# Adaptive-norm modulation slabs: 33 of 48 moved from TensorE matmuls to accumulating VectorE passes

**Trace summary.** One profiled execution on the slowest core, in us unless ns is written; L12 is line 12 of the kernel. 1 busy time (PEld: TensorE's weight loads), 2 busy tenths in 40 slices (PEclk: granted clock), 3 DMA queues, 4 the chain that ended last, 5 costly groups with the idle time before them and its releaser, 6 DMA issues.

```text
span 1994.2 us, 36918 instructions; the slowest of 8 cores (1977.7 to 1994.2 us)
## 1 busy us (share of the span) xinstructions
PE 1870.7 (94%) x13308; PEld 941.7 (47%) x13308; DVE 969.6 (49%) x1541; ACT 1092.4 (55%) x1612; POOL 316.5 (16%) x425
## 2 busy tenths in 40 slices
PE   1798999999999989999999999999999998899999
PEld 1244666444444455444444466644444444544444
DVE  0685555733124388533248655574322537864311
ACT  2678998632027797531148789964310768863200
POOL 1453111000005400000025411100000350000000
PEclk9899999999999999999999999999999998999999
DMA  9688655276338871484455675544834687325351
GB/s 182 139 164 168 109 107 106 44 127 127 66 69 163 187 227 58 81 145 92 85 92 130 172 132 99 99 81 85 148 66 83 119 182 210 110 43 98 77 121 43
DMA packets 61449, 231.20 MB, mean 116 GB/s; under 512 B 18144, under 2 KB 18272, under 8 KB 42848
## 3 DMA queue, kind: packets, MB, share of 16 engines
q0 software_dynamic: 35504, 160.53, 46.4%
q1 hardware_dynamic: 25776, 68.32, 10.0%
HBM read 346.36 MB, written 37.75 MB: 193 GB/s over the span
## 4 chain that ended last, share of the span: by engine, by line
PE 72%; ACT 11%; DMA 8%; issue 6%; DVE 3%; POOL 0%; ACTq 0%; DVEq 0%; SPq 0%; POOLq 0%
PE ps L936 22%; PE ps L922 22%; ACT work L1022 7%; PE ps L728 6%; PE ps L910 6%; PE ps L791 5%; PE ps L735 3%; PE ps L773 2%; DMA nk<-work 2%; DMA nv<-vst 2%; DMA slab<-w_qk 2%; PE ps L696 1%; DMA slab<-w_ada 1%; PE ps L878 1%; ACT work L1040 1%
## 5 line engine op out<-in xcount | busy, mean ns | idle before, releaser
L922 PE MATMUL ps<-hT,slab 128*128 128x512 bf16 x2048 | 446.5, 379 | 2.8 <-ACT hT L980 2.8
L936 PE MATMUL ps<-work,slab 128*128 128x512 bf16 x2048 | 443.2, 379 | 0.0
L1022 ACT ACTIVATE work<-ps 128x1024 bf16<-128x1024 f32 x320 | 305.3, 1023 | 24.9 <-PE ps L773 24.7
L936 PEld LDWEIGHTS ps<-work,slab 128*128 128x128 bf16 x2048 | 200.4, 98 | 241.6
L922 PEld LDWEIGHTS ps<-hT,slab 128*128 128x128 bf16 x2048 | 199.5, 98 | 242.5 <-issue 4.6
L728 PE MATMUL ps<-hT,slab 128*128 128x512 bf16 x1024 | 246.5, 384 | 15.9 <-DMA slab<-w_qk 9.7
L791 PE MATMUL ps<-work 128*128 128x129 bf16 x2560 | 202.9, 221 | 4.5 <-issue 3.5
L1258 DVE SCALAR_TENSOR_TENSOR xT_sb<-ps,modT,xT_sb 128x512 f32<-128x512 f32 x64 | 48.0, 751 | 304.0 <-PE ps L936 304.0
L791 PEld LDWEIGHTS ps<-work 128*128 128x128 bf16 x2560 | 146.7, 97 | 76.5 <-issue 69.4
L969 ACT ACTIVATE sqs<-xT_sb 128x512 bf16<-128x512 f32 x70 | 43.4, 628 | 239.8 <-DVE xT_sb L1258 226.0
L728 PEld LDWEIGHTS ps<-hT,slab 128*128 128x128 bf16 x1024 | 100.0, 98 | 139.2 <-issue 24.6
(11 more groups left out here) (139 smaller groups left out, 2154.5 us busy)
## 6 DMA issues: line engine op xcount, KB each, us to landing
slab<-w_fc POOLq DMA_DIRECT2D x64, 1024.0 KB, 8.9
slab<-w_ada POOLq DMA_DIRECT2D x48, 1024.0 KB, 9.8
slab<-w_qk POOLq DMA_DIRECT2D x16, 1024.0 KB, 10.3
nk<-work SPq DMA_DIRECT2D x64, 256.0 KB, 4.5
nv<-vst SPq DMA_DIRECT2D x56, 256.0 KB, 5.2
tabs<-bias SPq DMA_DIRECT2D x16, 896.0 KB, 7.4
hT<-bias SPq DMA_DIRECT2D x16, 896.0 KB, 6.2
slab<-w_v POOLq DMA_DIRECT2D x8, 1024.0 KB, 9.7
```

Source lines behind the costliest of these rows:

```text
L922: ins = e.matmul(bank(n % 4), slab(it)[:, kc * 512 + (f % 4) * 128:kc * 512 + (f % 4) * 128 + 128], h3[:, kc, half(hf)], start=kc == 0, st ...
L936: ins = e.matmul(bank(g % 4), slab(it)[:, kc * 128:(kc + 1) * 128], h1T[:, kc, half(hf)], start=kc == 0, stop=kc == 31)
L1022: e.activation(out=PT[(n % 160 + 4) % 6], in_=ps[:, 1024 * (n % 2):1024 * (n % 2) + 1024], func=AF.Exp, scale=0.125)._wait_ge(sd_mm, n + 1 ...
```

**Timings so far.**

- time, median of 3 (lowest to highest): 1992.79 us (1990.81 to 1993.17)
- span of the profiled execution, slowest core: 1994.2 us
- spans of the eight cores: 1977.7 to 1994.2 us
- TensorE matmul busy: 1870.7 us (94%)
- ScalarE busy: 1092.4 us (55%)
- VectorE busy: 969.6 us (49%)
- chain that ended last: TensorE 72%, ScalarE 11%, DMA 8%, issue 6%, VectorE 3%
- one-column matmuls of the modulation, L696: x1536, chain share 1%

**Computes.**

```python
def modulation(cond, w_ada_l, b_ada_l):          # w_ada_l: 1024 x 6144
    m = (jax.nn.silu(cond) @ w_ada_l + b_ada_l)[:, None, :]
    return jnp.split(m, 6, axis=-1)              # shift, scale, gate; shift, scale, gate
...
def mlp_residual(x, shift, scale, gate, g, w1, w2):
    h = rms_norm(x, g) * (1 + scale) + shift
    return x + gate * (jnp.square(jax.nn.relu(h @ w1)) @ w2)
...
for l in range(4):
    # h = rms_norm(x, g) * (1 + scale) + shift; q, k, v = h @ w_qkv
    # l even: differential attention (softmax 1 - lambda * softmax 2), l odd: neighbourhood attention
    # x = x + gate * (o @ w_o), then mlp_residual
```

**Patch.** Of the 48 slabs, 33 are stored in DRAM with output columns on partitions and all 1024 inputs along the row (`slabs_by_column`). For them VectorE multiplies a 128x1024 piece by the conditioning and sums each row, four pieces per slab. The conditioning is broadcast to all partitions once per layer, by eight 128-column matmuls against the identity and one ScalarE copy (`scb`). Twelve slabs are taken in `f1`, one piece after every second tile from tile 28 on; 21 in `f2`, seven per layer, one piece after every quarter of every second tile. Eleven slabs stay in the differential attention (nine in layer 0, two in layer 2) and four ahead of layer 0.

```diff
@@ -32,6 +32,15 @@
     for i, g in enumerate(groups):
         out += g + extra.get(i, [])
     return out
+
+
+ADV_F1 = {l: [(l + 1, s + (l != 1)) for s in range(4)] for l in range(3)}
+ADV_F2 = {l: [(l + 1, s + (l != 1)) for s in range(4, 11)] for l in range(3)}
+
+
+def on_dve(l, s):
+
+    return any((l, s) in part for tab in (ADV_F1, ADV_F2) for part in tab.values())
 
 
 def by_te(l, w, hf):
@@ -102,7 +111,7 @@
 
 
 def diff_order(l):
-    ada = [(l, s) for s in range(4, 12)] + [(l + 1, s) for s in range(8)]
+    ada = [(k, s) for k in (l, l + 1) for s in (range(4, 12) if k == l else range(8)) if not on_dve(k, s)]
     tiles = [(u, kb) for u in range(16) for kb in range(10)]
     out = [("ds", l) + tiles[0], ("ds", l) + tiles[1]]
     ahead = 2
@@ -113,7 +122,7 @@
         out.append(("dv", l, u, kb))
         if u > 0 and kb in (2, 4, 8):
             out.append(("de", l, u - 1, {2: 1, 4: 2, 8: 3}[kb]))
-        if kb in (2, 4):
+        if kb in (2, 4) and u < len(ada):
             out.append(("adh" if kb == 2 else "ada",) + ada[u])
         if kb == 9:
             out.append(("de", l, u, 0))
@@ -179,10 +188,11 @@
     for c in range(8):
         extra.setdefault(2 + c, []).append(("ntw", l, 1, c, 1))
         extra.setdefault(3 + c, []).append(("nap", l, 1, c, 1))
-    ada = {0: [(1, s) for s in range(8, 12)], 1: [(2, s) for s in range(4)], 2: [(3, s) for s in range(8, 12)]}.get(l, [])
-    for i, it in enumerate(ada):
-        extra[26 + 8 * i] = [("adh",) + it, ("ada",) + it]
-    out = spread(groups, extra)
+    parts = [("adv",) + it + (b,) for it in ADV_F1.get(l, []) for b in range(4)]
+    for i, it in enumerate(parts):
+        extra.setdefault(28 + 2 * i, []).append(it)
+    out = ([("scb", l)] if l in ADV_F2 else []) + spread(groups, extra)
+    parts = [("adv",) + it + (b,) for it in ADV_F2.get(l, []) for b in range(4)]
     late_modd = [("modd", l + 1, 0)] if l + 1 < DEPTH else []
     if l + 1 < DEPTH and is_na(l + 1):
         out += [("bt", l + 1, u) for u in range(2)]
@@ -191,6 +201,8 @@
     for g, (m, hf) in enumerate(F2_ORDER):
         for q in range(4):
             out.append(("f2", l, m, hf, q))
+            if g % 2 == 0 and parts:
+                out.append(parts.pop(0))
             if l + 1 < DEPTH and q == 1 and g > 0:
                 pm, phf = F2_ORDER[g - 1]
                 out += sq(l + 1, 0, pm, phf)
@@ -227,7 +239,7 @@
 def slab_key(it):
 
     kind = it[0]
-    if kind in ("adh", "ada"):
+    if kind in ("adh", "ada", "adv"):
         return ("ada", it[1], it[2])
     if kind == "qk":
         return ("qk", it[1], it[3] // 2)
@@ -343,6 +355,8 @@
     ot_before = {it: sum(1 for k in order[:at[it]] if k[0] == "de" and k[3] == 3) for it in order if it[0] == "adh"}
     CONST_POOL = 16 * 3
 
+    adv_before = {it: count("adv", it) for it in order if it[0] == "modd"}
+
     def din(name, shape):
         return nc.dram_tensor(name, list(shape), F32, kind="ExternalInput").ap()
 
@@ -398,6 +412,8 @@
         ckT = sb("ckT_sb", (128, 8, L_CTX), BF16)
         tabs = sb("tabs", (128, 4096), F32)
         tab = [tabs[:, i * NT:(i + 1) * NT] for i in range(4)]
+        scbb = qO[:, 0, :]
+        advp = [qO.rearrange("p c t -> p (c t)").bitcast(F32)[:, 512 + 1024 * i:1536 + 1024 * i] for i in range(2)]
         hT32 = hT.bitcast(F32)
         bt = [tabs[:, 0:2048], tabs[:, 2048:4096], hT32[:, 0:2048], hT32[:, 2048:4096]]
         bt = [b[:, 0:1792].rearrange("p (h n) -> p h n", h=2) for b in bt]
@@ -443,6 +459,7 @@
         x_ld = [sem("x_ld0"), sem("x_ld1")]
         slab_ld = [sem("slab_ld%d" % i) for i in range(NS)]
         ada_mm, ada_ok, modv_ok = sem("ada_mm"), sem("ada_ok"), sem("modv_ok")
+        scbb_mm, scbb_ok, adv_mm, adv_ok = sem("scbb_mm"), sem("scbb_ok"), sem("adv_mm"), sem("adv_ok")
         n_ad, n_sqp = sem("n_ad"), sem("n_sqp")
         n_sq, n_mm, n_ln, n_rs, n_tw, n_h = [sem(k) for k in ("n_sq", "n_mm", "n_ln", "n_rs", "n_tw", "n_h")]
         att_ld, ones_ok, tab_ld, tab_ok = sem("att_ld"), sem("ones_ok"), sem("tab_ld"), sem("tab_ok")
@@ -553,6 +570,8 @@
                 it = last_use[slab_before[key]]
                 if it[0] == "ada":
                     e.wait_ge(ada_mm, nth[it] + 1)
+                elif it[0] == "adv":
+                    e.wait_ge(adv_mm, nth[it] + 1)
                 elif it[0] == "qk":
                     e.wait_ge(q_mm, nth[it] + 1)
                 elif it[0] == "v":
@@ -679,7 +698,7 @@
             e.matmul(ps[:, 7 * 512:7 * 512 + 4], onesf[:, :], lamp[:, :], start=True, stop=True).then_inc(lam_mm, 1)
             for it in order:
                 kind, n = it[0], nth[it]
-                key = slab_key(it) if kind != "ld" else None
+                key = slab_key(it) if kind not in ("ld", "adv") else None
                 if key is not None:
                     e.wait_ge(slab_ld[slab_buf[key]], 16 * slab_load[key])
                 if kind in ("adh", "ada"):
@@ -698,6 +717,11 @@
                                            scb[:, kc:kc + 1], start=kc == 0, stop=kc == 7)
                     if kind == "ada":
                         ins.then_inc(ada_mm, 1)
+                elif kind == "scb":
+                    for kc in range(8):
+                        ins = e.matmul(ps[:, 3072 + kc * 128:3200 + kc * 128], scb[:, kc:kc + 1].to_broadcast([128, 128]),
+                                       identb[:], start=True, stop=True)
+                    ins.then_inc(scbb_mm, 1)
                 elif kind == "nsq":
                     l, w, hf, c = it[1:]
                     if n == 0:
@@ -967,6 +991,8 @@
                         else:
                             e.wait_ge(n_ad, add_nth[it[1:]] - 1)
                     e.activation(out=nsq_slot(l, w, c, hf), in_=xT[:, c, half(hf)], func=AF.Square).then_inc(n_sq, 1)
+                elif kind == "scb":
+                    e.activation(out=scbb, in_=ps[:, 3072:4096], func=AF.Copy)._wait_ge(scbb_mm, n + 1).then_inc(scbb_ok, 1)
                 elif kind == "nrs":
                     l, w, hf = it[1:]
                     e.activation(out=rsn[hf], in_=bank(4 + hf), func=AF.Ln, bias=EPS, scale=1.0 / D) \
@@ -1086,9 +1112,26 @@
                     e.tensor_tensor(out=modT[:, l, 4 * s:4 * s + 4], in0=ps[:, b * 512:b * 512 + 4],
                                     in1=badaT[:, 48 * l + 4 * s:48 * l + 4 * s + 4], op=ALU.add) \
                         ._wait_ge(ada_mm, n + 1).then_inc(ada_ok, 1)
+                elif kind == "adv":
+                    l, s, b = it[1:]
+                    if b == 0:
+                        key = slab_key(it)
+                        e.wait_ge(scbb_ok, count("scb", it))
+                        e.wait_ge(slab_ld[slab_buf[key]], 16 * slab_load[key])
+                    if n >= 2:
+                        e.wait_ge(adv_mm, n - 1)
+                    e.scalar_tensor_tensor(out=advp[b % 2], in0=slab(it)[:, 1024 * b:1024 * (b + 1)], scalar=1.0, in1=scbb,
+                                           op0=ALU.mult, op1=ALU.mult,
+                                           accum_out=modT[:, l, 4 * s + b:4 * s + b + 1]).then_inc(adv_mm, 1)
+                    if b == 3:
+                        e.tensor_tensor(out=modT[:, l, 4 * s:4 * s + 4], in0=modT[:, l, 4 * s:4 * s + 4],
+                                        in1=badaT[:, 48 * l + 4 * s:48 * l + 4 * s + 4], op=ALU.add) \
+                            ._wait_ge(adv_mm, n + 1).then_inc(adv_ok, 1)
                 elif kind == "modd":
                     l, w = it[1:]
                     e.wait_ge(ada_ok, ada_before[it])
+                    if adv_before[it]:
+                        e.wait_ge(adv_ok, adv_before[it] // 4)
                     e.scalar_tensor_tensor(out=modv[:, l, 8 * w:8 * w + 8], in0=modT[:, l, 24 * w + 8:24 * w + 16],
                                            scalar=1.0, in1=gnorm[:, 16 * l + 8 * w:16 * l + 8 * w + 8],
                                            op0=ALU.add, op1=ALU.mult).then_inc(modv_ok, 1)
@@ -1361,6 +1404,11 @@
         k, m = w.shape[0] // 128, w.shape[1] // n
         return w.reshape(k, 128, n, m).transpose(2, 1, 0, 3).reshape(n, 128, k * m)
 
+    def slabs_by_column(w, n):
+
+        w = np.asarray(w, np.float32)
+        return w.T.reshape(n, -1, 128, w.shape[0]).transpose(0, 2, 1, 3).reshape(n, 128, -1)
+
     qk_cols = np.concatenate([np.concatenate([np.arange(256 * j, 256 * j + 256), 1024 + np.arange(256 * j, 256 * j + 256)])
                               for j in range(4)])
     w_qkv = [np.asarray((w_qkv_diff, w_qkv_na)[l % 2][l // 2], np.float32) for l in range(DEPTH)]
@@ -1376,7 +1424,8 @@
     badaT = np.concatenate([col_t(b_ada[l], 48) for l in range(DEPTH)], axis=1)
     gnorm = np.concatenate([col_t(g, 8) for l in range(DEPTH) for g in (norm_mix_g[l], norm_mlp_g[l])], axis=1)
     shared = {
-        "w_ada": f(np.stack([slabs_of(w_ada[l], 12) for l in range(DEPTH)])),
```

(2 more changed lines are left out.)

**Forecast.** TensorE was taken to bound both MLP products and ScalarE's exponentials to pace the differential attention, TensorE close behind. 1992.8 - 9.6 - 5.0 + 1.0 gave 1979 us, range 1972 to 1987.

**Outcome.** Change in run time: -1.0%.

The changed kernel ran at 0.9895 of the time before, 95% interval 0.9873 to 0.9916: about 1971.1 us against 1992.0 us, its undisturbed runs at 1969.3 and 1970.6 us. The forecast was 1979 us, with a lower bound of 1972. In some executions single cores or a die run at a lower granted clock (0.84 to 0.98 instead of 0.99) and take longer; the raw median of this measurement, 2033.65 us, holds two such runs and says nothing of the change. Measured a second time, with the kernel before timed beside it, the changed kernel came to 0.9919, interval 0.9895 to 0.9943 (1978.5 us beside 1994.8 us). The gain is 16 to 21 us.

A forecast was written before the change was run, and what follows sets the result against it.

The forecast's parts named there:

- main step: First MLP product: each of twelve slabs pushes the next product matmul back 0.80 us, unhidden; moving them saves 9.6 us.
- its own sum: Whole kernel: 1992.8 - 9.6 (first MLP product) - 5.0 (differential attention) + 1.0 (broadcasts) = 1979 us.
- The accumulating passes on VectorE: Both MLP products: 132 added passes over 1024 elements, taken as 1.3 us each, fit with four buffers of slack.
- DMA in the second product: Second MLP product: DMA share rises from 0.39 with 8 slabs to about 0.73, still below saturation.
- The slower outcome that was named: MLP: passes of 2.5 us or more, or late slabs, lose some 8 us per layer, about 2003 us; slower 0.06.
- The broadcast of the conditioning: Three broadcasts, about 0.8 us of TensorE each, mostly inside its wait for the last normalised chunk: 1 us in all.
- The attention's term: Differential attention: 21 units each lose one slab and 0.24 us of ScalarE idling, 5.0 us in all.
- the wait that was named: Differential attention: ScalarE idles 0.24 us per unit for scores delayed by a slab's first half; 0.38 us ahead stays.

**Why the prediction held in its main step and missed the size.**

Forecast were 1979 us with a range of 1972 to 1987; measured were 1971.1 us at first (ratio 0.9895) and a ratio of 0.9919 the second time. The direction held; the forecast gain, 13.6 us by its own sum, came out as 16 to 21 us.

**The main cause: twelve slabs out of the first MLP product.** The forecast was that the 32 one-column matmuls of each slab pushed the product matmuls behind them back by 0.80 us with nothing to hide it, 9.6 us in all. This held, and it is the largest part of the measured gain. The first product of layers 0 to 2 fell from 114.99 to 111.34 us; the output projection ahead of it rose from 29.36 to 29.81 us in layers 0 and 2 and from 31.24 to 31.86 us in layer 1. Over the three layers that is 9.4 us. With these twelve slabs alone moved to VectorE, the kernel took 1977.0 us beside 1991.2 us, and projection plus first product were 9.6 us shorter.

**The accumulating passes on VectorE are hidden.** Forecast at 1.3 us each, they take 1.22 us and 0.08 us for reading the sum. With all 132 left out, the first and second product took 111.34 and 110.72 us, as with them. DMA in the second product rose to a share of 0.83, where 0.73 was forecast, and no matmul there waits longer. The slower outcome that was named, through passes of 2.5 us or late slabs, did not come.

**The broadcast of the conditioning, forecast at 1 us in all, costs 0.3 us.** Put alone into the old kernel it made the output projection of layers 0 and 2 0.45 us longer and the first product 0.45 us shorter; only in layer 1 were 0.3 us left. It runs while TensorE would wait for the last normalised chunk.

**The attention's term was sized wrong: 1.9 us instead of 5.0 by the wait that was named.** The forecast took ScalarE's wait of 0.24 us for scores from each of the 21 units (one pass over ten key blocks) that lost a slab, 5.0 us, and called the rest fixed. A unit without a slab goes from 10.39 to 10.30 us, 0.09 less, 1.9 us over 21 units: ScalarE, no longer held up for scores, comes 0.20 to 0.27 us too early to a logarithm whose input goes from TensorE's accumulators through VectorE, GpSimd and VectorE again. The wait turned into another one. Moving the two halves of each slab's matmuls two key blocks later in the old kernel showed it too: the first wait went, the second came, and the unit stayed at 10.39 us.

The attention as a whole still gained 2.4 to 3.9 us, most of the rest in the first two units of layer 2 and for a reason that was not forecast. In the second of them, two weight loads of one pair of score matmuls stood 1.1 to 1.9 us apart on six of eight cores in the old kernel, with no wait that the profile shows, and each time TensorE went on 1.2 to 1.5 us after a 16 KB packet of instructions had landed. On the cores where this packet landed 7.7 us or more into the unit, the unit took 10.7 to 13.0 us; after the change it landed within 6.0 us and the unit took 10.2 to 10.3 us. The same came with all attention slabs left on TensorE and only 336 of the one-column matmuls dropped from the first product: the unit took 10.2 us on all cores. So this part of the gain goes with where the program's instruction blocks land and not with a slab taken out of the unit, and that the attention came as near to its forecast as it did is luck. No run moved the blocks alone, so the block as the cause is read from the times in the traces.

**What failed and put the time under the range: the sum counted only stretches where something changed.** It held the prologue and the first projection, whose instructions are the same, at no change. They took 172.1 to 173.4 us in three executions of kernels with the old program length, and 166.4 and 169.5 us in two of the changed kernel: 3 to 7 us that the forecast had at zero. Without them the MLP stages and the attention give 11.8 to 13.3 us, near the 13.6 of the forecast; with them the first measurement came out 0.9 us under the range. On one core TensorE waited there 49.0 us for weight slabs in a kernel of the old length and 39.8 us in the changed one. Part is chance: the second measurement of the changed kernel gave 0.9919 instead of 0.9895 and would lie within the forecast's range if put on the time before (1976 us). But the kernels in which only the first product's twelve or only the attention's 21 slabs were moved (169.6 and 168.8 us) and the one with the passes left out (168.0 us) were low too. The old kernel with the broadcast and its semaphores alone was not (171.6 us), nor clearly was the old kernel with 336 fewer slab matmuls (171.3 us). So the low start goes with the kernels that store slabs by output column and give them to VectorE, passes or no passes. What in them speeds the first loads is open.

**What to carry to other kernels.**

A chain of tiny matmuls inside a stretch that TensorE fills costs what it pushes the next matmuls back, here 0.80 us for 32 of them, and VectorE did these matrix-vector products at no cost, with the weights laid so that outputs are on partitions and with a gap per tile on the engine: of the 12 x 0.80 = 9.6 us, 9.4 came back. Where two engines take turns, as in the attention, a wait taken from one can come back as the next wait of the same loop: 0.24 us removed left 0.09 us. And before an effect of a few us is believed, run the old kernel again: two stages with unchanged instructions differed by 2 to 6 us between two profiles, one of them by chance. A stop with no wait shown may be a late block of instructions: the DMA records of the instruction queue can tell.

**What the runs showed of the hardware.**

An accumulating product over 128 x 1024 with bf16 inputs and a float32 output took 1.22 us, the same as the float32 product of that size in the attention (1.23 us), so bf16 inputs gained nothing here.

Loads at the start, with all cores fetching their first slabs, spread from core to core by 6 to 11 us within one execution without disturbed cores: in the changed kernel's second measurement prologue and first projection took 162.9 to 171.8 us. The Trainium skill, "HBM Reference", states at its start that HBM is shared between pairs of cores; no run here separates that from other causes.

Instructions too come by DMA: the kernel before shows 118 packets and 1.93 MB on the first instruction queue, 16.4 KB each, the kernel after, with 1032 matmuls fewer, 110 and 1.80 MB. The Trainium skill, "Runtime: NRT & Kernel Launch", § Instruction fetch mechanics, states blocks of 16 KiB that the sequencer fetches through its own queue; the packet size agrees. In the differential attention of all ten traces, 88 times TensorE's weight loads stopped for over 1 us with no wait shown, and each stop ended 0.8 to 1.6 us after such a packet had landed, with the packets some 9 to 10 us apart. A late block costs TensorE time here; what makes it late, no run shows.
